# Tile 1's rows among the first weights, tile 2's rows ahead of the residual blocks, in a fused decoder layer on 8 cores

### What does this kernel compute?

```python
h = rms(x, norm_w); z = h @ w_in            # 1024 -> 2304: q 512 | k 128 | v 128 | g_a 512 | u 512 | g_p 512
q, k = rms(q per head), rms(k per head)
a = sliding_window_attention(q, k, v, window=128, sinks)     # 8 heads, 2 kv heads, blocks of 128
p = pool(u)                                  # trailing means over 2/4/8/16 positions, per-group map, scale
y = x + concat(a * silu(g_a), p * silu(g_p)) @ w_out
# the same for 128 sample rows against cached k, v and pooling rows; new caches are outputs too
```

### What was edited?

Only the order of work changes; no operation is added or removed. `LOADS` puts the row blocks 5 to 8 among the first weight pairs, and the order of the weight pairs changes with it: pair 6, one of the two that hold the attention gate, is now the last. On SyncE `xr0` moves from the front to behind `ld.10` to `ld.13`. The lists of TensorE, ScalarE, VectorE and GpSimd are remade for it: tile 1's projections come ahead of the end of tile 0's attention, the first output blocks of tile 0 come later, and the sample block's steps move from the middle to a place behind the output blocks of tile 1. The diff, cut to the heads of the lists and the places named:

```diff
-LOADS = [('w', 2), ('c', 0), ('w', 0), ('x', 9), ('x', 4), ('w', 3), ('w', 1), ('w', 4), ('x', 5), ('w', 6), ('w', 5),
-         ('wp', 0), ('x', 6), ('x', 7), ('w', 7), ('x', 8), ('w', 8), ('wo', 0), ('wo', 1), ('wo', 2), ('wo', 3),
+LOADS = [('c', 0), ('w', 0), ('x', 9), ('x', 4), ('x', 5), ('x', 6), ('w', 3), ('x', 7), ('w', 4), ('w', 2), ('x', 8),
+         ('wp', 0), ('w', 8), ('w', 1), ('w', 5), ('w', 7), ('w', 6), ('wo', 0), ('wo', 1), ('wo', 2), ('wo', 3),
          ('wo', 4), ('wo', 5), ('wo', 6), ('wo', 7)]
     "PE": """
-        warm.0.6 xt.0@0 warm.1.5 xt.1@1 warm.3.5 xt.2@2 warm.5.4 xt.3@3 z1.0.5@0 z.0.5 z1.0.0@1 z.0.0 z1.0.1@2
-        z.0.1 z1.0.4@3 nrm.0.0@0 z.0.4 z1.0.6@2 z.0.6 xt.4@0 nrm.0.6@3 z1.0.2@1 z.0.2 z1.h.2@0 z.h.2 z1.h.1@3
-        z.h.1 z1.0.3@2 z1.0.8@1 z.0.8 z.0.3 z1.0.7@0 z.0.7 nrm.0.8@3 xt.5@2 nrm.0.7@2 z1.h.0@3 z.h.0 z1.0.9@1
-        nrm.h.0@2 z.0.9 ga1.0.0@2 nrm.0.9@0 ga.0.0 ga1.0.1@3 ga.0.1 ga1.0.2@0 ga.0.2 z1.0.14@1 z.0.14 sc.0.2
-        xt.6@2 z1.0.15@3 pp.0.0@1 xt.7@0 z.0.15 z1.0.17@2 z.0.17 sc.0.3 z1.0.16@1 z.0.16 sc.0.4 xt.8@0 pv.0.2
-        pv.0.3 pp.0.1@3 pp.0.3@2 z1.1.2@0 z.1.2 z1.1.5@1 z.1.5 tr.0.1@3 pp.0.2@2 z1.1.15@0 xt.9@1 z.1.15 sc.0.5
+        warm.0.6 xt.0@0 warm.1.5 xt.1@1 warm.3.5 xt.2@2 warm.5.4 xt.3@3 z1.0.0@0 z.0.0 z1.0.1@1 z.0.1 nrm.0.0@2
+        xt.4@3 z1.h.1@1 z.h.1 xt.5@3 z1.0.6@2 z.0.6 z1.h.0@1 z.h.0 xt.6@0 nrm.0.6@3 nrm.h.0@0 z1.0.7@3 z.0.7
+        xt.7@0 z1.0.4@2 z.0.4 z1.0.5@1 z.0.5 nrm.0.7@0 z1.0.9@2 z.0.9 xt.8@0 z1.0.16@1 z.0.16 z1.0.17@3
+        nrm.0.9@0 z.0.17 z1.0.2@1 z.0.2 z1.0.3@3 z.0.3 z1.h.2@0 z.h.2 z1.0.8@1 z.0.8 z1.0.14@2 z.0.14 nrm.0.8@3
+        z1.0.15@0 z.0.15 ga1.0.0@3 ga.0.0 ga1.0.1@1 ga.0.1 ga1.0.2@2 ga.0.2 ga1.0.3@0 ga.0.3 sc.0.2 pp.0.0@3
+        pp.0.3@1 z1.1.8@2 z.1.8 xt.9@0 z1.1.0@3 z.1.0 pp.0.2@1 nrm.1.8@0 sc.0.3 z1.1.7@1 pv.0.2 nrm.1.0@0 z.1.7
...
     "ACT": """
-        xs.8 sc.0.3 z.0.15 z.0.17 z.0.16 xs.9 z.1.2 z.1.5 sc.0.4 xs.10 sc.0.5 z.1.9 z.1.15 z.1.16 xs.11 nrm.1.9
+        ga.0.0 ga.0.1 ga.0.2 ga.0.3 xs.10 z.1.8 sc.0.2 nrm.1.8 z.1.0 sc.0.3 nrm.1.0 z.1.7 sc.0.0 xs.11 nrm.1.7
...
     "SP": """
-        xr0 ld.10 sld ld.11 ld.12 ld.13 ld.14 out.0.1.1 ld.15 ld.16 ld.17 out.0.2.1 out.0.3.1 oldp old.0 old.1
-        old.2 old.3 snu old.4 old.5 snk old.6 old.7 out.0.0.1 out.1.0.1 out.1.1.1 out.s.0.1 fin_u out.1.2.1
-        out.1.3.1 fin_kv out.2.0.1 out.2.1.1 out.2.2.1 out.2.3.1 out.3.0.1 out.3.1.1 out.3.2.1 out.3.3.0
+        ld.10 sld ld.11 ld.12 ld.13 xr0 ld.14 ld.15 ld.16 ld.17 out.0.1.1 out.0.0.1 oldp out.0.2.1 old.0 old.1
+        old.2 old.3 old.4 out.0.3.1 old.5 old.6 out.1.0.1 old.7 out.1.1.1 out.1.2.1 snk snu fin_kv fin_u
+        out.1.3.1 out.s.0.1 out.2.0.1 out.2.1.1 out.2.2.1 out.2.3.1 out.3.0.1 out.3.1.1 out.3.2.1 out.3.3.0
```

More of the change, by code:

```diff
@@ L95 @@
-        out1.3.1.0@0 out.3.1.0 out1.3.1.1@2 out.3.1.1 tr.3.3@3 out1.3.2.0@1 out.3.2.0 out1.3.2.1@0 out.3.2.1
-        out1.3.3.0@2 out.3.3.0 out1.3.3.1@3 out.3.3.1
+        warm.0.6 xt.0@0 warm.1.5 xt.1@1 warm.3.5 xt.2@2 warm.5.4 xt.3@3 z1.0.0@0 z.0.0 z1.0.1@1 z.0.1 nrm.0.0@2
+        xt.4@3 z1.h.1@1 z.h.1 xt.5@3 z1.0.6@2 z.0.6 z1.h.0@1 z.h.0 xt.6@0 nrm.0.6@3 nrm.h.0@0 z1.0.7@3 z.0.7
+        xt.7@0 z1.0.4@2 z.0.4 z1.0.5@1 z.0.5 nrm.0.7@0 z1.0.9@2 z.0.9 xt.8@0 z1.0.16@1 z.0.16 z1.0.17@3
+        nrm.0.9@0 z.0.17 z1.0.2@1 z.0.2 z1.0.3@3 z.0.3 z1.h.2@0 z.h.2 z1.0.8@1 z.0.8 z1.0.14@2 z.0.14 nrm.0.8@3
@@ new lines @@
+        z1.0.15@0 z.0.15 ga1.0.0@3 ga.0.0 ga1.0.1@1 ga.0.1 ga1.0.2@2 ga.0.2 ga1.0.3@0 ga.0.3 sc.0.2 pp.0.0@3
+        pp.0.3@1 z1.1.8@2 z.1.8 xt.9@0 z1.1.0@3 z.1.0 pp.0.2@1 nrm.1.8@0 sc.0.3 z1.1.7@1 pv.0.2 nrm.1.0@0 z.1.7
+        sc.0.0 z1.1.9@2 pp.0.1@0 z.1.9 pv.0.3 nrm.1.7@3 sc.0.1 z1.1.2@0 z.1.2 pv.0.0 z1.1.5@3 z.1.5 tr.0.1@0
+        nrm.1.9@1 sc.0.4 z1.1.4@3 pv.0.1 z.1.4 xt.10@1 sc.0.5 xt.11@0 z1.1.16@2 z.1.16 z1.1.1@3 sc.0.6 xt.12@1
+        z.1.1 tr.0.0@0 pv.0.4 z1.1.17@1 z.1.17 xt.13@3 z1.1.3@0 z.1.3 pp.1.3@2 ga1.1.1@3 pp.1.2@1 ga.1.1 sc.0.7
@@ new lines @@
+        pv.0.5 z1.2.17@2 z.2.17 z1.2.8@0 pv.0.6 z.2.8 ga1.1.0@1 tr.0.2@3 ga.1.0 pv.0.7 nrm.2.8@2 z1.2.7@3 z.2.7
+        z1.2.5@1 z.2.5 tr.0.3@2 nrm.2.7@0 z1.1.6@1 z.1.6 z1.2.2@2 z.2.2 nrm.1.6@0 z1.2.3@3 z.2.3 ga1.1.2@2
+        ga.1.2 sc.1.0 ga1.1.3@0 ga.1.3 sc.1.1 z1.2.16@3 pv.1.0 z.2.16 z1.2.4@1 z.2.4 z1.1.15@2 z.1.15 sc.1.2
+        z1.1.14@0 pv.1.1 z.1.14 sc.1.3 xt.14@3 out1.0.1.0@1 pv.1.2 pp.1.1@2 pp.1.0@0 xt.15@3 out.0.1.0 tr.1.0@2
+        sc.1.4 ga1.2.0@3 ga.2.0 out1.0.1.1@0 sc.1.5 out.0.1.1 xt.16@1 out1.0.0.0@2 pv.1.3 out.0.0.0 z1.2.1@0
@@ new lines @@
+        out1.0.0.1@1 xt.17@3 sc.1.6 out.0.0.1 z.2.1 out1.0.2.0@2 out.0.2.0 z1.3.0@3 out1.0.2.1@1 pv.1.4
+        out.0.2.1 tr.1.1@0 pv.1.5 z.3.0 sc.1.7 z1.2.6@2 nrm.3.0@1 z.2.6 ga1.2.1@0 z1.3.4@1 pv.1.6 z.3.4 tr.1.2@3
+        pv.1.7 ga.2.1 nrm.2.6@1 ga1.2.2@3 ga.2.2 z1.3.9@1 tr.1.3@2 z.3.9 ga1.2.3@0 ga.2.3 nrm.3.9@2 z1.2.0@3
+        z.2.0 out1.0.3.0@0 out.0.3.0 z1.3.6@2 nrm.2.0@1 z.3.6 out1.0.3.1@0 z1.2.9@1 nrm.3.6@3 z.2.9 out.0.3.1
+        z1.s.0@3 nrm.2.9@2 pp.2.3@0 z.s.0 pp.2.2@0 sc.2.0 out1.1.0.0@2 out.1.0.0 nrm.s.0@1 z1.3.17@0 sc.2.1
@@ new lines @@
+        out1.1.0.1@1 pv.2.0 out.1.0.1 sc.2.2 pv.2.1 z.3.17 out1.1.1.0@2 out.1.1.0 z1.3.7@3 tr.2.0@1 out1.1.1.1@0
+        sc.2.3 out.1.1.1 pv.2.2 out1.1.2.0@2 sc.2.4 out.1.2.0 pv.2.3 out1.1.2.1@1 sc.2.5 out.1.2.1 ga1.3.0@0
+        sc.2.6 pv.2.4 ga.3.0 tr.2.1@2 pv.2.5 ga1.3.1@1 sc.2.7 ga.3.1 z.3.7 pv.2.6 z1.3.16@2 nrm.3.7@0 tr.2.2@1
+        z.3.16 ga1.3.2@1 ga.3.2 pv.2.7 z1.3.2@0 z.3.2 z1.3.3@3 z.3.3 kt.0@2 tr.2.3@1 ga1.3.3@0 ga.3.3 kt.1@3
+        hist.0@2 hist.1@1 snk@0 ssc.0@3 snu@2 ssc.1@1 z1.3.1@0 pp.s.0@3 z.3.1 z1.2.14@1 z.2.14 pp.s.1@2 spv@30
@@ new lines @@
+        pp.s.2@2 pp.2.0@1 pp.s.3@0 z1.3.8@3 z.3.8 z1.3.14@2 z.3.14 nrm.3.8@1 z1.2.15@0 z.2.15 z1.3.5@2 z.3.5
+        out1.1.3.0@1 sc.3.0 fin_u@3 out.1.3.0 sc.3.1 out1.1.3.1@2 pv.3.0 out.1.3.1 pp.2.1@3 pp.3.0@1 out.s.0.1@0
+        sc.3.2 out1.2.0.0@2 out.2.0.0 sc.3.3 out1.2.0.1@3 out.2.0.1 z1.3.15@0 pp.3.3@1 pv.3.1 out1.2.1.0@2
+        out.2.1.0 sc.3.4 out1.2.1.1@3 out.2.1.1 z.3.15 pp.3.2@1 out1.2.2.0@2 pv.3.2 out.2.2.0 pv.3.3
+        out1.2.2.1@3 pp.3.1@0 tr.3.0@1 out.2.2.1 sc.3.5 out1.2.3.0@2 out.2.3.0 tr.3.1@3 sc.3.6 out1.2.3.1@0
@@ L97 @@
+        pv.3.4 out.2.3.1 out1.3.0.0@1 pv.3.5 sc.3.7 out.3.0.0 out1.3.0.1@2 pv.3.6 out.3.0.1 tr.3.2@3 pv.3.7
+        out1.3.1.0@0 out.3.1.0 out1.3.1.1@1 out.3.1.1 tr.3.3@2 out1.3.2.0@3 out.3.2.0 out1.3.2.1@0 out.3.2.1
+        out1.3.3.0@1 out.3.3.0 out1.3.3.1@2 out.3.3.1
     """,
     "ACT": """
-        xs.0 xs.1 xs.2 xs.3 z.0.5 xs.4 z.0.0 z.0.1 nrm.0.0 z.0.4 z.0.6 nrm.0.6 z.0.2 z.h.2 z.h.1 xs.5 z.0.8
-        z.0.3 z.0.7 nrm.0.8 nrm.0.7 z.h.0 nrm.h.0 z.0.9 xs.6 nrm.0.9 xs.7 ga.0.0 ga.0.1 z.0.14 ga.0.2 sc.0.2
@@ L106 @@
-        nrm.2.7 z.2.6 nrm.2.6 z.2.0 nrm.2.0 z.3.6 nrm.3.6 z.3.9 nrm.3.9 z.2.9 ssc.0 nrm.2.9 ssc.1 ga.2.3 z.2.8
-        nrm.2.8 z.3.3 sc.2.0 sc.2.1 z.3.16 z.3.17 sc.2.2 z.3.14 sc.2.3 sc.2.4 z.3.15 ga.3.0 sc.2.5 sc.2.6 ga.3.1
-        sc.2.7 sc.3.0 z.3.1 sc.3.1 sc.3.2 sc.3.3 sc.3.4 ga.3.2 sc.3.5 ga.3.3 sc.3.6 sc.3.7
+        xs.0 xs.1 xs.2 xs.3 xs.4 z.0.0 z.0.1 xs.5 nrm.0.0 z.h.1 xs.6 xs.7 z.0.6 z.h.0 nrm.0.6 nrm.h.0 z.0.7 xs.8
+        z.0.4 nrm.0.7 z.0.5 xs.9 z.0.9 z.0.16 z.0.17 nrm.0.9 z.0.2 z.0.3 z.h.2 z.0.8 nrm.0.8 z.0.14 z.0.15
@@ new lines @@
+        ga.0.0 ga.0.1 ga.0.2 ga.0.3 xs.10 z.1.8 sc.0.2 nrm.1.8 z.1.0 sc.0.3 nrm.1.0 z.1.7 sc.0.0 xs.11 nrm.1.7
+        z.1.9 z.1.2 sc.0.1 z.1.5 nrm.1.9 sc.0.4 z.1.4 xs.12 sc.0.5 xs.13 xs.14 z.1.1 z.1.16 z.1.17 sc.0.6 z.1.3
+        xs.15 sc.0.7 ga.1.1 z.2.8 z.2.17 ga.1.0 nrm.2.8 z.2.7 z.2.5 nrm.2.7 z.1.6 z.2.2 nrm.1.6 z.2.3 sc.1.0
+        ga.1.2 ga.1.3 z.2.16 sc.1.1 z.2.4 sc.1.2 z.1.15 z.1.14 sc.1.3 xs.16 sc.1.4 xs.17 ga.2.0 sc.1.5 z.2.1
+        sc.1.6 z.3.0 sc.1.7 nrm.3.0 z.2.6 z.3.4 nrm.2.6 ga.2.1 ga.2.2 z.3.9 ga.2.3 nrm.3.9 z.2.0 nrm.2.0 z.3.6
@@ L109 @@
+        nrm.3.6 z.2.9 nrm.2.9 z.s.0 sc.2.0 nrm.s.0 sc.2.1 sgs z.3.17 sc.2.2 sc.2.3 sc.2.4 sc.2.5 sc.2.6 ga.3.0
+        ga.3.1 z.3.7 sc.2.7 nrm.3.7 z.3.16 ga.3.2 z.3.2 z.3.3 ga.3.3 ssc.0 ssc.1 z.3.1 z.2.14 z.3.8 z.3.14
+        nrm.3.8 z.3.5 sc.3.0 z.2.15 sc.3.1 sc.3.2 sc.3.3 z.3.15 sc.3.4 sc.3.5 sc.3.6 sc.3.7
     """,
     "DVE": """
-        xh.0 xh.1 xe.0 xh.2 xe.1 xh.3 xe.2 xe.3 xh.4 nq.0.0 xe.4 nq.0.6 pd.0.0 xh.5 xe.5 nq.0.8 pd.0.3 nq.0.7
-        nq.h.0 pd.0.1 xh.6 nq.0.9 xh.7 pd.0.2 xe.6 pp.0.0 xe.7 mk.0.2 xh.8 mk.0.3 xe.8 eb.0.1 pp.0.1 pp.0.3 xh.9
@@ L113 @@
[L113 to L122, removed]
@@ L123 @@
-        out.2.1.0 mk.3.2 te.2.3 mk.3.3 out.2.1.1 eb.3.0 out.2.2.0 mk.3.4 te.3.0 eb.3.1 out.2.2.1 mk.3.5 te.3.1
-        out.2.3.0 eb.3.2 out.2.3.1 mk.3.6 out.3.0.0 mk.3.7 te.3.2 out.3.0.1 eb.3.3 out.3.1.0 out.3.1.1 te.3.3
-        out.3.2.0 out.3.2.1 out.3.3.0 out.3.3.1
+        xh.0 xe.0 xh.1 xh.2 xe.1 xh.3 xe.2 xe.3 xh.4 xe.4 xh.5 nq.0.0 xe.5 xh.6 xh.7 xe.6 nq.0.6 nq.h.0 xe.7
```

(24 more changed lines are left out.)

### What did one profiled run look like?

How to read it: one execution, slowest core, us unless ns; L and a number is a source line. 1 busy time by engine, 2 the same in 40 slices (tenths; PEclk the granted TensorE clock), 3 DMA queues, 4 the chain that set the end, 5 groups by cost and what they waited for, 6 DMA issues and landing times.

```text
span 285.2 us, 5575 instructions; the slowest of 8 cores (279.2 to 285.2 us)
## 1 busy us (share of the span) xinstructions
PE 255.4 (90%) x1859; PEld 125.9 (44%) x1859; DVE 153.0 (54%) x268; ACT 175.9 (62%) x271; POOL 84.9 (30%) x92
## 2 busy tenths in 40 slices
PE   5867979999049999999999999989999999999995
PEld 1326543444024654544464474434434445445442
DVE  1651356675027869273158761433274885965752
ACT  3614677994079887588678667766346885328500
POOL 0593176314402011241176541000007731013110
PEclk9999999999859999999999999997799999999999
DMA  6799999999990429904000000012024344552133
GB/s 147 193 159 197 208 186 242 175 222 241 244 276 20 147 88 289 260 20 75 2 0 2 0 3 2 23 56 77 0 83 151 106 132 147 168 203 93 76 147 151
DMA packets 11374, 35.71 MB, mean 125 GB/s; under 512 B 2000, under 2 KB 2544, under 8 KB 11201
## 3 DMA queue, kind: packets, MB, share of 16 engines
q1 hardware_dynamic: 7119, 24.35, 26.2%
q0 software_dynamic: 4080, 10.88, 21.6%
q10 hardware_dynamic: 146, 0.11, 0.2%
HBM read 34.67 MB, written 11.21 MB: 161 GB/s over the span
## 4 chain that ended last, share of the span: by engine, by line
PE 65%; DMA 23%; POOL 4%; issue 3%; DVE 2%; ACT 2%; SPq 1%; DVEq 0%; ACTq 0%; POOLq 0%
PE B L494 21%; PE B L595 20%; DMA win<-w_in 13%; DMA xb<-xh 10%; PE B L508 7%; PE BS L542 3%; PE BO L562 3%; PE B L485 2%; PE B L518 2%; PE B L570 1%; POOL mixt L1015 1%; PE B L471 1%; PE B L449 1%; POOL win L964 1%; PE B L530 1%
## 5 line engine op out<-in xcount | busy, mean ns | idle before, releaser
L494 PE MATMUL B<-hT,win 128*128 128x512 bf16 x408 | 99.0, 383 | 3.4 <-DVE mixTs L852 1.6
L595 PE MATMUL B<-wout,mixT 128*128 128x512 bf16 x256 | 63.4, 388 | 0.0
L494 PEld LDWEIGHTS B<-hT,win 128*128 128x128 bf16 x408 | 38.0, 98 | 46.7 <-issue 9.0
L1015 POOL TENSOR_TENSOR mixt<-og,sga 128x512 bf16<-128x512 f32 x16 | 22.2, 1389 | 81.5 <-DVE og L876 58.9
L761 ACT ACTIVATE PT<-BS 128x1024 bf16<-128x1024 f32 x32 | 32.7, 1023 | 21.5 <-PE BO L562 12.9
L1000 POOL TENSOR_TENSOR pta<-uT 128x527 f32<-128x527 f32 x16 | 18.4, 1149 | 88.3 <-DVE dT L834 52.7
L595 PEld LDWEIGHTS B<-wout,mixT 128*128 128x128 bf16 x256 | 23.6, 100 | 27.1 <-issue 4.9
L861 DVE TENSOR_TENSOR PT<-PT,cstf 128x1024 bf16<-128x1024 bf16 x32 | 24.4, 761 | 16.2 <-ACT PT L761 15.9
L508 PE MATMUL B<-win,hT 128*128 128x512 bf16 x128 | 32.2, 389 | 0.8 <-DVE mixT L882 0.5
L790 DVE SCALAR_TENSOR_TENSOR hn<-xb,st,nwb_s 128x1024 bf16<-128x1024 f32 x16 | 21.9, 1367 | 18.4 <-ACT st L695 18.4
L542 PE MATMUL BS<-qTn,kTn 64*128 64x512 bf16 x64 | 12.7, 392 | 10.3 <-ACT PT L761 10.2
(11 more groups left out here) (139 smaller groups left out, 312.2 us busy)
## 6 DMA issues: line engine op xcount, KB each, us to landing
xb<-xh SPq DMA_DIRECT2D x12, 512.0 KB, 8.6
yb<-xh SPq DMA_DIRECT2D x12, 512.0 KB, 6.4
y<-yb SPq DMA_DIRECT2D x12, 512.0 KB, 3.0
win<-w_in POOLq DMA_DIRECT2D x9, 512.0 KB, 19.8
xb<-xh POOLq DMA_DIRECT2D x4, 512.0 KB, 29.8
wout<-w_out POOLq DMA_DIRECT2D x8, 256.0 KB, 43.1
y<-xb SPq DMA_DIRECT2D x3, 512.0 KB, 2.8
nks<-ck SPq DMA_DIRECT2D x3, 256.0 KB, 8.1
```

Source lines behind the costliest of these rows:

```text
L494: ins = h.matmul(bank[:, 0:T], win[:, j, k, :], H[:, k, 0:T], start=(k == 0), stop=(k == 7))
L595: ins = h.matmul(bank[:], mixT[src % 2][:, m, b * 128:(b + 1) * 128], wout[:, m, nh * 512:(nh + 1) * 512], start=(m == 0), stop=(m == 7))
L1015: h.tensor_tensor(out=mixt[:], in0=og[:], in1=sga[:, b, :], op=ALU.mult).then_inc(s_mixa, 1)
```

### How long did it take before?

| | |
|---|---|
| median of 3 runs | 285.46 us (285.3 to 285.96) |
| profiled execution, its own time | 286.73 us |
| its span, slowest core | 285.2 us |
| spans of the 8 cores | 279.2 to 285.2 us |
| mean granted TensorE clock | 0.967 to 0.970 |
| TensorE busy | 255.4 us (90%) |
| ScalarE busy | 175.9 us (62%) |
| VectorE busy | 153.0 us (54%) |
| GpSimd busy | 84.9 us (30%) |
| moved by DMA | 35.71 MB, mean 125 GB/s |

### What did the forecast say?

TensorE, busy for 90% of the span, was taken as the bound, so only its idle time could be won: 285.5 - 10.2 - 1.5 + 1.9 + 1.3 = 277.0 us, range 273.0 to 283.5.

### What happened to the run time?

The edit saved 3.1% of the run time.

| | before | after |
|---|---|---|
| median of 4 runs | 285.38 us (284.44 to 285.96) | 276.09 us (275.11 to 278.56) |
| ratio, 95% interval | | 0.969 (0.962 to 0.976) |
| profiled execution, its own time | 286.73 us | 275.94 us |
| span of the slowest core | 285.2 us | 274.4 us |
| TensorE busy on it | 255.4 us (90%) | 252.8 us (92%) |

The kernel is 3.1% faster.

The account below looks back on a forecast made before the run.

Parts of the forecast that it names:

- The transfer: SyncE's load of row block 10: with 2 MB less ahead on its queue it lands some 15 us earlier.
- The removed stall: TensorE's idle time at 70 to 82 us, behind ScalarE's read of row block 10: all 10.2 us go.
- The slow restart behind the stall: TensorE's first matmuls after the idle time at 70 to 82 us ran slow: some 1.5 us more goes.
- The cost at the start: 18.34 to 55.83 us: TensorE gets 1.9 us less done before the last weight pair, which lands near 55.8 us again.
- New short waits in the middle: The reshuffled middle of the kernel: new short waits cost 1.3 us, a guess.
- The strongest way to a slower kernel: TensorE starves for weight pairs three and four, clock drops; ScalarE, at block 10, holds it at 60 us: 288 us.

### Why was the prediction right?

**Main cause.** Before the change TensorE stood still for 10.2 us around 70 to 82 us because ScalarE, working through a fixed list, waited there for row block 10, which SyncE had issued behind four residual blocks (2 MB) that nobody needed yet. The transfer order carries the gain, and it needs lists that fit: the old lists with rows first took 279.8 us, the new lists with residual blocks first 289.4 us, both together 276.1 us, neither 285.8 us (285.4 us beside the 276.1). From one SyncE order to the other the time falls by 5.9 us with the old lists and by 13.3 us with the new ones. The late transfer costs this much only because its reader stands ahead of ready steps: the old kernel with every transfer left as it was, and only ScalarE's and VectorE's steps on row blocks 10 and 11 moved behind steps that were ready, took 280.0 us. In the changed kernel the idle time between 70 and 82 us is 0.1 us.

**The transfer.** Block 10 was forecast to land some 15 us earlier, about when ScalarE is done with the gates. It landed at 63.4 us and not at 78.9, 15.5 us earlier, and ScalarE took it at 63.92 us without waiting. Right.

**The removed stall, forecast as all of its 10.2 us.** Measured 10.1 us. Right. That it did not come back elsewhere was not a matter of course: with the rows moved ahead and nothing else, TensorE waited 4.8 us at 76 to 81 us for an add whose residual block landed late. In the changed kernel the first such add stands at 129.56 us, more than 40 us after the last of the four blocks has landed.

**The slow restart behind the stall, forecast as 1.5 us of gain.** Right in kind, too small. Here are stretches of the kernel before (from:to, length, busy time and count of PE, PEld, DVE, ACT and POOL, then the granted clock, DMA share, GB/s):

```profile
76.00:82.00 6.00, 0.00 (x0) 0.01 (x1) 0.98 (x1) 2.73 (x6) 0.00 (x0) 0.51 1.00 226
82.00:84.00 2.00, 1.98 (x6) 0.70 (x7) 0.90 (x2) 1.97 (x3) 0.00 (x0) 0.50 0.89 344
84.00:86.00 2.00, 2.00 (x13) 0.89 (x12) 0.37 (x2) 1.21 (x3) 0.00 (x0) 0.50 0.77 289
86.00:88.00 2.00, 2.00 (x10) 0.91 (x9) 1.46 (x3) 1.92 (x3) 1.00 (x1) 0.91 0.06 25
```

TensorE had nothing to do from about 72 us on, the granted clock fell to 0.51, that is the 1.2 GHz level, and it stayed at 0.50 for the first 4 us of work. Work at half rate loses half its time, which gives an estimate from these rows of 0.50 x 2 + 0.50 x 2 + 0.09 x 2 = 2.2 us. The prediction had compared two groups of matmuls and left out the scores, the norm and the value matmuls between them (0.61, 0.59 and 0.64 us here, and 0.39, 0.38 and 0.41 us for the same groups at full clock). The Trainium skill, TensorE: Matmul & The Clock Gate, section "Part 1: The HAM clock gate", makes throttled the default state, released by activity; the rows agree, with the stall ahead of the fall and 4 us of work ahead of the rise. TensorE's busy time fell by 2.6 us in all; where the last 0.4 us went is open.

**The cost at the start, forecast 1.9 us.** The size was near, 1.4 us of busy time less between 18.34 and 55.83 us, but by luck, as the reason given was wrong. The step said that TensorE would run out of work before the last weight pair landed, and that the gate projections would wait for it. They did not: TensorE began them at 56.26 us without a wait, and the pair had landed by 54.9 us, when SyncE issued the rows that wait for it. These are TensorE's waits in that stretch after the change (who waited <- whom for: us in total, times, longest):

```profile
PE B L490 <- DMA win<-w_in: 1.5, 1, 1.5
PE B L494 <- DMA win<-w_in: 1.4, 2, 1.1
PE B L518 <- ACT sq L710: 1.4, 2, 0.8
PE B L485 <- DVE mixT L797: 1.1, 1, 1.1
PE B L518 <- DVE hT L797: 1.0, 1, 1.0
PE B L449 <- DVE hn L790: 1.0, 2, 0.5
PE B L494 <- ACT sgp L734: 0.2, 1, 0.2
```

And before it:

```profile
PE B L490 <- DMA win<-w_in: 2.7, 1, 2.7
PE B L494 <- DVE hT L797: 1.1, 1, 1.1
PE B L518 <- DVE hT L797: 0.9, 1, 0.9
PE B L494 <- DVE qTn L819: 0.6, 1, 0.6
PE B L518 <- ACT sq L710: 0.5, 1, 0.5
PE B L508 <- ACT lnb L752: 0.3, 1, 0.3
PE B L494 <- DMA win<-w_in: 0.2, 1, 0.2
```

Both lists hold a wait that began before the stretch. These are the first matmuls behind them, after and before (start, duration, the wait in brackets):

```profile
18.88 1.91 PE L490 MATMUL B<-hT,win 128*128 128x256 bf16 x16 [1.54 <-DMA win<-w_in]
...
18.34 1.89 PE L494 MATMUL B<-hT,win 128*128 128x512 bf16 x8 [1.05 <-DVE hT L797]
```

Without the 1.0 us of the first and the 1.05 us of the second that lie ahead of 18.34 us, waits for weights fell from 2.9 to 1.9 us, and waits for ScalarE and VectorE grew from 2.3 to 4.6 us. These engines were late with the halo's and tile 1's rows (scaling, copies) and with the squares of the norms of q and k, which stand on ScalarE behind squares of rows. It fits the new order, where tile 1's row blocks come while tile 0 has only its first projections to cover them; no run tested it alone.

**New short waits in the middle, forecast 1.3 us, as a guess.** Too large. Measured +0.3 us ahead of 18.34 us, +0.6 us from 55.83 to 70 us and -0.4 us behind 82 us, 0.5 us together.

**The sum.** The forecast was 277.0 us, 8.5 us less than before. In the trace: -10.1 (stall) - 2.6 (busy time, the clock above all) + 1.4 (start) + 0.5 (the rest) = -10.8 us, the difference of the spans. The measured median is 276.09 us, 9.3 us below before. The stall's term was right to 0.1 us; the other three all erred to the side of too little gain, by 1.1, 0.5 and 0.8 us.

**The strongest way to a slower kernel.** It was to be TensorE starved for weights twice for 4 us and dropping to the low clock, and ScalarE held by block 10 behind the gates. The starving did not happen: the longest wait for weights in that stretch was 1.5 us on the slowest core. The low clock did come, with no wait for weights above 1.7 us, on five of the eight cores (below), though not on the slowest. The second is what the new lists do when the transfer order is left as it was: 12.4 us of stall and 289.4 us, where the forecast of that way was 288 us. So the risk was real and the one move on SyncE took it away.

What stays open: the weight order was not tried without the other new lists, so how much of the start's cost is its own is not known. Nor were the residual adds moved later by themselves: that they are what the remade lists add to the transfer order (279.8 against 276.1 us) is argued from the 4.8 us wait.

### What carries over to other kernels?

When an engine works through a fixed list, look for a ready step behind one that waits for a transfer, and ask of that transfer what was issued ahead of it and when that is first read: here 2 MB whose first reader came later stood in front of rows that were due. Move the whole run of transfers that falls due next and not only the one that the waits name (one block alone gained 0.8 us, all four 5.9 us), and move the readers of what you push back too, or the wait comes back in their name (3.9 us of VectorE on the first residual block). Where the transfer cannot come earlier, moving its reader behind ready steps gave as much here (280.0 against 279.8 us). Lists and transfer order are one choice: each half of this change alone gave 279.8 and 289.4 us, both together 276.1 us.

### What did the hardware show beyond that?

A stretch of many short waits can cost the clock as well as one long stall. After the change the mean granted clock from 18.34 to 30 us was 0.71 to 0.90 on five of the eight cores (1.00 on the other three); before it was 0.85 on one core and 1.00 on seven. On core 5 no wait of TensorE in 18 to 30 us was longer than 1.17 us, and yet the granted clock was 0.50 from 24 to 28 us (columns as in the stretches before, the clock behind the five engines):

```profile
20.00:22.00 2.00, 0.46 (x3) 0.21 (x4) 1.28 (x1) 1.91 (x5) 2.00 (x5) 1.00 0.98 174
22.00:24.00 2.00, 0.95 (x13) 0.81 (x13) 1.37 (x2) 1.72 (x6) 1.70 (x4) 0.68 1.04 209
24.00:26.00 2.00, 1.93 (x16) 1.41 (x14) 1.46 (x3) 1.70 (x4) 0.00 (x0) 0.50 1.10 256
26.00:28.00 2.00, 2.00 (x6) 0.63 (x5) 1.68 (x2) 1.65 (x4) 0.00 (x0) 0.50 0.93 170
```

There 8 matmuls of 512 columns took 3.62 us, and 1.89 us a little later. The slowest core of the profiled execution, core 3, was one of those that kept clock 1.00, with waits of up to 1.10 us in the same order of work. So these rows don't show what decides, and the low clock at the start is not what set the time of this execution.
